# Rotary queries two heads to a tile, latents' casts on another engine, and weight pieces loaded to other places

**Profiler page.** How to read it: one execution, slowest core, us unless ns; L and a number is a source line. 1 busy time by engine, 2 the same in 40 slices (tenths; PEclk the granted TensorE clock), 3 DMA queues, 4 the chain that set the end, 5 groups by cost and what they waited for, 6 DMA issues and landing times.

```text
span 477.1 us, 9217 instructions; the slowest of 8 cores (471.4 to 477.1 us)
## 1 busy us (share of the span) xinstructions
PE 435.7 (91%) x2996; PEld 236.8 (50%) x2996; DVE 316.7 (66%) x515; ACT 247.5 (52%) x385; POOL 100.7 (21%) x198
## 2 busy tenths in 40 slices
PE   0669999999998699999999999999998999999992
PEld 0224556545453356656554344744443556665581
DVE  2248318867766769997337626657857989995486
ACT  0700049421327658887328768131237878885352
POOL 0730020711426112222403000000316122221000
PEclk9969989999999989999999999999999999999997
DMA  6999999997369999999886974244058999999036
GB/s 197 232 167 173 175 178 164 170 193 115 59 106 146 175 172 189 181 194 187 104 141 122 150 140 82 42 128 70 20 89 120 198 188 183 186 189 155 1 132 223
DMA packets 118751, 69.66 MB, mean 146 GB/s; under 512 B 104220, under 2 KB 106908, under 8 KB 117040
## 3 DMA queue, kind: packets, MB, share of 16 engines
q0 software_dynamic: 11760, 32.29, 43.0%
q1 hardware_dynamic: 106512, 36.73, 39.7%
q10 hardware_dynamic: 432, 0.04, 0.1%
HBM read 69.35 MB, written 6.82 MB: 160 GB/s over the span
## 4 chain that ended last, share of the span: by engine, by line
PE 72%; DMA 8%; DVE 6%; issue 4%; POOL 3%; SPq 3%; ACT 2%; DVEq 0%; ACTq 0%; POOLq 0%
PE psS L474 19%; PE psO L623 9%; PE psS L636 8%; PE psS L597 7%; PE psS L602 6%; PE psO L474 5%; PE psS L552 3%; DMA work<-w_mod 3%; DMA work<-work 3%; SPq L1535 3%; DMA xT_s<-xT 2%; PE psS L415 2%; PE psS L330 2%; DVE xT_s L1223 1%; PE psS L544 1%
## 5 line engine op out<-in xcount | busy, mean ns | idle before, releaser
L1179 DVE TENSOR_SCALAR_CACHE_REDUCE work<-psS 128x1536 f32<-128x1536 f32 x64 | 111.8, 1754 | 18.6 <-ACT work L844 7.5
L474 PE MATMUL psS<-hT,ring 128*128 128x512 bf16 x440 | 104.2, 384 | 1.6 <-ACT hT L764 1.2
L844 ACT ACTIVATE work<-work,lowest 128x1536 bf16<-128x1536 f32 x52 | 81.4, 1568 | 5.4 <-DVE work L1179 3.0
L597 PE MATMUL psS<-knT,qnT 128*128 128x512 bf16 x192 | 73.0, 380 | 2.5 <-DVE work L1179 2.0
L602 PE MATMUL psS<-krall,qrT 68*128 68x512 bf16 x192 | 73.1, 381 | 0.0
L474 PEld LDWEIGHTS psS<-hT,ring 128*128 128x128 bf16 x440 | 42.5, 99 | 52.7 <-issue 5.7
L623 PE MATMUL psO<-work,hT 128*128 128x256 bf16 x384 | 48.4, 277 | 4.9 <-DMA work<-work 4.9
L623 PEld LDWEIGHTS psO<-work,hT 128*128 128x128 bf16 x384 | 37.7, 99 | 17.4 <-issue 6.6
L636 PE MATMUL psS<-mixT,ring 128*128 128x512 bf16 x176 | 39.8, 379 | 0.2
L1423 POOL TENSOR_TENSOR work<-work,mixT 128x256 f32<-128x256 f32 x32 | 21.5, 671 | 82.9 <-ACT work L851 82.9
L801 ACT ACTIVATE mixT<-psS,bias 128x512 bf16<-128x512 f32 x13 | 8.4, 690 | 49.6 <-DVE bias L942 41.5
(11 more groups left out here) (201 smaller groups left out, 674.2 us busy)
## 6 DMA issues: line engine op xcount, KB each, us to landing
ring<-w_in POOLq DMA_DIRECT2D x9, 1024.0 KB, 13.9
xT_s<-xT SPq DMA_DIRECT2D x8, 512.0 KB, 10.4
ring<-w_out POOLq DMA_DIRECT2D x4, 1024.0 KB, 10.1
work<-w_mod POOLq DMA_DIRECT2D x13, 256.0 KB, 10.5
mslot<-w_mod POOLq DMA_DIRECT2D x13, 256.0 KB, 13.8
ring<-w_in POOLq DMA_DIRECT2D x4, 512.0 KB, 10.7
ckvT_out<-work SPq DMA_DIRECT2D x4, 512.0 KB, 5.8
ring<-w_mod POOLq DMA_DIRECT2D x8, 256.0 KB, 11.8
```

Of the source, the lines that this page charges most:

```text
L474: ins = e.matmul(psG[b], slot[:, k * w + off:k * w + off + 128], hT[:, k, hsl(half)], start=(k == 0), stop=(k == 7))
L597: e.matmul(psG[b], qnT[h][:, t * 128:(t + 1) * 128], knT[h][:, c * 512:(c + 1) * 512], start=True, stop=False)
L844: e.activation(out=prob[u % 5], in_=ssb[u % 2], func=AF.Exp, scale=-1.0, bias=lowest[:, u % 4:u % 4 + 1], accum_out=sums[:, u % 4:u % 4 + ...
L1179: e.tensor_scalar(out=ssb[u % 2], in0=psS[u % 2][:, :], scalar1=1.0, scalar2=None, op0=ALU.mult, op1=ALU.min, accum_out=lowest[:, u % 4:u ...
```

**Timings so far.**

| what | before |
|---|---|
| time, median of 3 runs (lowest to highest) | 480.0 us (478.86 to 480.3) |
| the profiled execution's own time | 478.75 us |
| its span on the slowest core (of 8: 471.4 to 477.1) | 477.1 us |
| TensorE matmuls busy | 435.7 us (91%) |
| VectorE busy | 316.7 us (66%) |
| ScalarE busy | 247.5 us (52%) |
| GpSimd busy | 100.7 us (21%) |
| share of the last chain: TensorE / DMA / VectorE | 72% / 8% / 6% |

**Task.**

```python
def mixer_layer(x, mod, ...):
    shift, scale, gate = jnp.split(mod, 3, axis=-1)          # mod = silu(c) @ w_mod + b_mod
    h = rmsnorm(x, g_norm) * (1.0 + scale[:, None]) + shift[:, None]
    u = h @ w_in
    cq, ckv_raw, kr, g_mla, px, g_pool, cb, cc, ch, g_conv = jnp.split(u, offs, axis=-1)
    q = (rmsnorm(cq, g_q) @ w_uq).reshape(B, L, MLA_HEADS, QK_DIM)   # 4 heads, 128 + 64 rotary
    q_nope, q_rope = q[..., :NOPE_DIM], q[..., NOPE_DIM:]
    ckv = rmsnorm(ckv_raw, g_kv)
    if rope is not None:
        q_rope = apply_rope(q_rope, cos[:, None], sin[:, None])  # x1 c - x2 s, x2 c + x1 s
        kr = apply_rope(kr, cos, sin)
    # keys and values from the context's latents and these
    kv = (ckv_all @ w_ukv).reshape(B, ckv_all.shape[1], MLA_HEADS, NOPE_DIM + V_DIM)
    attn = mla_attention(q_nope, q_rope, k_nope, kr_all, v)
    pool = pool_mix(px, pool_w, pool_s)
    conv = cb * short_conv(cc * ch, conv_w)
    mixed = jnp.concatenate([silu(g_mla) * attn, silu(g_pool) * pool, silu(g_conv) * conv], axis=-1)
    return x + gate[:, None] * (mixed @ w_out), ckv, kr
```

**Modification.** It does six things. The rotary queries of two heads share one tile: 32 columns of the first halves of both heads, then the second halves, and no extra columns; the rotation is then one product over 128 rows, two over 64 rows with the halves swapped, and two sums of 32 rows to a head. The key's rotation uses the same function. The casts of the normalised latents move from VectorE, in the norms, to ScalarE, behind the key tile ("kn", 2, 0). The convolution's steps follow its "ch" tiles, not its "cb" tiles, and GpSimd's gate product comes at the last "cb" tile. The ramp pieces lie in parts of `work` and are loaded one by one between key tiles, and not all at the first value tile; the transposes of the second and third pair wait until TensorE has taken the pieces under them. Two of the three early "late" pieces are issued at a "cb" tile. The query weights shrink to 2304 columns and the rotary table doubles.

```diff
@@ stage_steps
-        prep.append(("qn" if i % 2 == 0 else "qr", h, half))
+        if i % 2 == 0:
+            prep.append(("qn", h, half))
+        elif h % 2 == 0:
+
+            prep.append(("qr", h // 2, half))
...
-                if kind == "cb" and half == 1:
-                    conv += [("conv", idx, k) for k in range(7)]
+                if kind == "ch" and half == 1:
+                    conv += [("conv", idx, k) for k in range(5)]
@@ build_once
-    din("maskq", (4, T)); din("maskk", (4, NKEY)); din("cs", (128, T)); din("poolA", (128, 2176))
+    din("maskq", (4, T)); din("maskk", (4, NKEY)); din("cs", (128, 2, T)); din("poolA", (128, 2176))
...
-        wq = sb("wq", (128, 3, 1024), BF)
+        wq = sb("wq", (128, 3, 768), BF)
...
-        mramp = [[wq[:, i, 0:1024] for i in range(3)] +
-                 [ring[win_slot(l, 5)][:, i * 1024:(i + 1) * 1024] for i in range(4)] for l in range(DEPTH)]
+        mramp = [work[:, o:o + 512].bitcast(BF) for o in
+                 (W_KR, W_KR + 512, W_RS, W_RS + 512, W_RS + 1024, W_RS + 1536, W_PX + 512)]
@@ scalar, stage
+                        if (h, kb) == (2, 0):
+
+                            for i in range(2):
+                                for s, v in at("act", ("ckvn", l, i), ("v", l - 1, 11) if l else None):
+                                    e.wait_ge(s, v)
+                                e.activation(out=ckvall[:, i, 512:NKEY], in_=ckvT[:, i, :], func=AF.Copy).then_inc(
+                                    sig("a_kv", ("ckvall", l, i)), 1)
@@ vector, rope
-                for out1, rows, name in ((ropeA, slice(0, 64), "a"), (ropeB, slice(64, 128), "b")):
+                for out1, rows, i, part in ((ropeA, slice(0, 128), 0, "a"), (ropeB[0:64, :], slice(64, 128), 1, "b"),
+                                            (ropeB[64:128, :], slice(0, 64), 1, "c")):
...
-                        e.tensor_tensor(out=out1, in0=ps[rows, :], in1=cs[rows, hsl(half)],
-                                        op=ALU.mult).then_inc(sig("d_rope", made + (name,), *free), 1)
+                        e.tensor_tensor(out=out1, in0=ps[rows, :], in1=cs[rows, i, hsl(half)],
+                                        op=ALU.mult).then_inc(sig("d_rope", *made), 1)
...
-                e.tensor_tensor(out=out, in0=ropeA, in1=ropeB, op=ALU.add).then_inc(sig("d_rope", made), 1)
+                for out, r, made in outs:
+                    for low, r1 in ((0, r), (32, 64 + r)):
+                        e.tensor_tensor(out=out[low:low + 32, :], in0=ropeA[r1:r1 + 32, :], in1=ropeB[r1:r1 + 32, :],
+                                        op=ALU.add).then_inc(sig("d_rope", made), 1)
@@ vector, norms
-                    for s, v in at("dve", ("ckvn", l, i), ("v", l - 1, 11) if l else None):
-                        e.wait_ge(s, v)
-                    e.tensor_copy(out=ckvall[:, i, 512:NKEY], in_=ckvT[:, i, :]).then_inc(
-                        sig("d_norm", ("ckvall", l, i)), 1)
@@ gpsimd
-            def load_ramp(l):
-
-                for s, v in at("pool", ("qr", l, 3, 1), ("win used", l, 5)):
-                    e.wait_ge(s, v)
-                for i, (ll, j) in enumerate(ramp_pieces(l)):
-                    e.dma_start(out=mramp[l][i], in_=dr["w_mod"][ll, j]).then_inc(
-                        sig("mramp%d" % i, ("wmod", ll, j), by=16), 16)
+            def load_ramp(l, i):
+
+                for s, v in at("pool", *((("kro", l), ("kr bf", l, 1)) if i < 2 else (("pool", l, 1, 1),) if i == 6 else
+                                         (("cqn", l, 2), ("ckvn", l, 1)))):
+                    e.wait_ge(s, v)
+                ll, j = ramp_pieces(l)[i]
+                e.dma_start(out=mramp[i], in_=dr["w_mod"][ll, j]).then_inc(
+                    sig("mramp%d" % i, ("wmod", ll, j), by=16), 16)
...
-                    elif step == ("v", 0):
-                        load_ramp(l)
-                        if l == 0:
-                            late_pieces(0, 3)
+                    elif step[0] == "kn" and step[2] > 0 and step != ("kn", 0, 1) and step != ("kn", 0, 2):
+
+                        i = 2 * step[1] + step[2] - 1
+                        load_ramp(l, (2, 3, 4, 5, 0, 1)[i - 2])
+                    elif step == ("v", 0) and l == 0:
+                        late_pieces(2, 3)
+                    elif step == ("v", 5):
+                        load_ramp(l, 6)
...
-                    elif step[0] == "conv" and step[2] == 4:
-                        conv_gates(l, step[1])
+                    elif step[:2] == ("win", "cb") and step[3] == 1:
+                        if l == 0 and step[2] == 1:
+                            late_pieces(0, 2)
+                        conv_gates(l, step[2])
@@ sync
-                    for s, v in at("sp", ("exp", l, u), ("Ofull", l, p - 3) if p > 2 else None, ("ckvo", l, 0),
+                    for s, v in at("sp", ("exp", l, u), ("Ofull", l, p - 3) if p > 2 else ("ramp", l, 3 * p - 2) if p else None,
+                                   ("ckvo", l, 0),
```

More of the change, by code:

```diff
@@ L145, in stage_steps @@
     return out + [("mod",) + p for p in pieces]
+QUERIES_LAST = (("qr", 1, 1), ("qn", 3, 1))
 TILE_STEPS = ("win", "px", "v", "pool", "pooly", "kn", "qn", "qr", "mod")
@@ L224, in build_once @@
     din("xT", (D, T)); din("cvec", (128, 8)); din("ctx_ckvT", (DEPTH, 256, 512)); din("ctx_krT", (DEPTH, 64, 512))
-    din("maskq", (4, T)); din("maskk", (4, NKEY)); din("cs", (128, T)); din("poolA", (128, 2176))
+    din("maskq", (4, T)); din("maskk", (4, NKEY)); din("cs", (128, 2, T)); din("poolA", (128, 2176))
     din("convfix", (128, 1)); din("ident", (128, 128))
     din("w_mod", (DEPTH, 24, 128, 1024)); din("b_modT", (128, DEPTH, 24)); din("g_normT", (128, DEPTH, 8))
-    din("w_in", (DEPTH, 128, 8 * IN_W)); din("g_qT", (128, DEPTH, 3)); din("w_uq", (DEPTH, 128, 3072))
+    din("w_in", (DEPTH, 128, 8 * IN_W)); din("g_qT", (128, DEPTH, 3)); din("w_uq", (DEPTH, 128, 2304))
     din("g_kvT", (128, DEPTH, 2)); din("w_ukv", (DEPTH, 128, 2048)); din("pool_w", (DEPTH, 4, 64, 64))
@@ L250, in build_once @@
         pooledT = sb("pooledT", (128, 2, 512), BF)
-        cs = sb("cs_s", (128, T), F32)
-        wq = sb("wq", (128, 3, 1024), BF)
+        cs = sb("cs_s", (128, 2, T), F32)
+        wq = sb("wq", (128, 3, 768), BF)
         wkv = sb("wkv", (128, 2, 1024), BF)
@@ L286, in build_once @@
         rs = [work[:, W_RS + i * 1024:W_RS + (i + 1) * 1024] for i in range(2)]
-        ropeA, ropeB = work[0:64, W_ROPE:W_ROPE + 512], work[0:64, W_ROPE + 512:W_ROPE + 1024]
+        ropeA, ropeB = work[:, W_ROPE:W_ROPE + 512], work[:, W_ROPE + 512:W_ROPE + 1024]
         ssb = [work[:, i * 1536:(i + 1) * 1536] for i in range(2)]
@@ L444, in ramp_piece @@
                 for k in range(8):
-                    ins = e.matmul(psG[7][:, i:i + 1], mramp[l][i][:, k * 128:(k + 1) * 128], scb[:, k:k + 1],
+                    ins = e.matmul(psG[7][:, i:i + 1], mramp[i][:, k * 128:(k + 1) * 128], scb[:, k:k + 1],
                                    start=(k == 0), stop=(k == 7))
-                if i == 6:
-                    ins.then_inc(sig("pe_mod", ("ramp", l)), 1)
+                if i in (1, 4, 6):
+                    ins.then_inc(sig("pe_mod", ("ramp", l, i)), 1)
             def mod_piece(piece):
@@ L841, in exps @@
                                ("rec", l, (u - 4) // 2) if u > 3 else ("rec", l - 1, 15) if l else None,
-                               ("pool", l, 1, 1), ("qr", l, 3, 1), ("st", l, 0)):
+                               ("pool", l, 1, 1), ("qr", l, 1, 1), ("qn", l, 3, 1), ("st", l, 0)):
                     e.wait_ge(s, v)
@@ L975, in scales, with rope @@
                                        op0=ALU.add, op1=ALU.mult).then_inc(sig("d_mod", ("gs", l)), 1)
-            def rope(tile, half, out, made, shift=None):
+            def rope(tile, half, outs, shift=None):
                 ps = psG[banks.of[tile]]
@@ L982, in rope @@
                     e.wait_ge(s, v)
-                roped.append(made)
-                for out1, rows, name in ((ropeA, slice(0, 64), "a"), (ropeB, slice(64, 128), "b")):
-                    free = [("free", tile)] if name == "b" else []
+                roped.append(outs[-1][2])
+                for out1, rows, i, part in ((ropeA, slice(0, 128), 0, "a"), (ropeB[0:64, :], slice(64, 128), 1, "b"),
+                                            (ropeB[64:128, :], slice(0, 64), 1, "c")):
+                    made = [("rope part", tile, part)] + ([("free", tile)] if part == "c" else [])
                     if shift is None:
-                        e.tensor_tensor(out=out1, in0=ps[rows, :], in1=cs[rows, hsl(half)],
-                                        op=ALU.mult).then_inc(sig("d_rope", made + (name,), *free), 1)
-                    else:
[L990 to L993, removed]
+                        e.tensor_tensor(out=out1, in0=ps[rows, :], in1=cs[rows, i, hsl(half)],
```

(42 more changed lines are left out.)

**Outcome.** The edit saved 1.3% of the run time.

The kernel after takes 473.6 us (median of 4 runs, 473.16 to 473.9) against 480.15 us before (one run more than in the table above): a ratio of 0.9867 with a 95% interval from 0.9847 to 0.9888, faster by 6.5 us. The forecast was 471.0 us.

The account below looks back on a forecast made before the run. The prediction took TensorE to set the pace between the context's keys and the attention; 5.2 + 1 (casts) + 1 (scores' start) + 2 (transposes) = 9.2 us saved gave 471.0 us, range 466.0 to 477.5.

Parts of the forecast that it names:

- main term: Between the context's keys and the attention: halving rotary-query tiles from 16 to 8 takes 5.2 us off TensorE's chain.
- Eight rotary tiles fewer take 5.2 us off TensorE's chain: Between the context's keys and the attention, both layers: 8 rotary-query tiles of 0.65 us leave TensorE's chain, 5.2 us.
- VectorE's longer rotations, about 10 us net, are hidden: In both stages: VectorE's about 10 us net extra is nearly all hidden, VectorE being only about two thirds busy.
- Fewer loads in the way of the first transposes: At the attention's start: with most of ten loads issued earlier, about 2 us of TensorE's wait comes back.
- the 4.3 us wait: At the attention's start: TensorE stood 4.3 us for the first transposes, close behind ten loads; about 2 us expected back.
- The gate product behind the loads held the scores' start: At the attention's start: convolution and loads earlier end VectorE's wait for GpSimd; scores start 0.5 us sooner per layer, 1 us.
- Casts out of the way: In layer 0: the latents' casts stood ahead of the eviction TensorE waited for; moving them is worth about 1 us.

**Why the prediction was right in sum and wrong in its main term.**

The main cause of the faster time, as far as one part put back at a time shows it, is that the weight pieces for the attention's first units are now loaded during the stage and no longer just before the first transposes of layer 0's attention. With six of a layer's seven loads put back to the end of the stage and nothing else changed, the kernel took 480.3 us, as much as before; with them early it takes 473.6 us. The paired rotary tiles, which were to bring most of the gain, cost 3.5 us: with one head to a tile (single heads below) and all the rest of the change the kernel took 470.1 us. What is left when both are put back (the convolution's earlier place, the casts, the pieces' new places) is no small part either: that kernel took 473.1 us.

1. *Eight rotary tiles fewer take 5.2 us off TensorE's chain, and VectorE's longer rotations, about 10 us net, are hidden.* This step failed at the word hidden. VectorE's work grew about as forecast (8.8 us), and TensorE did lose the tiles, but it then waited for VectorE: on core 3 for 2.2 us at one bank in the part of layer 0's stage where the rotary tiles are made, 0.9 us in layer 1's, and not at all with one head to a tile. The wait in layer 0 also cost clock: the next projection tile took 3.11 us where others take 1.89, and the granted clock of that stage was 0.97 on four of eight cores, where it was 1.00 on all before. The share that VectorE was busy over a whole stage (two thirds) said nothing of the stretch in which rotations, query copies, projection evictions and the convolution follow each other. There VectorE was busy 9.25 of 10 us (110 to 120 us) and 9.71 of 10 us (120 to 130 us) on core 3 after. An instruction of 32 rows cost it as much as one of 64 or 128 rows, 0.68 us, so cutting a sum in two by rows doubled its price. With two sums to a pair, not four, and one to a key tile, not two (a kernel that leaves out the right partners of the rotation), the time was 470.4 us, which shows that it was the time of the sums.

2. *Even then the tiles do not give 5.2 us.* With two sums to a pair VectorE had less to do than with single heads, and still layer 0's stage was only 0.9 us and layer 1's 0.7 us shorter than with single heads, 1.5 us for 5.2 us of matmuls (differences of medians over the cores). The stages end with TensorE waiting 1.4 and 1.6 us for an eviction that stands behind the convolution on VectorE, where with single heads it does not wait; that TensorE only reaches this eviction sooner with fewer tiles between fits these waits, but was not tried by itself.

3. *Fewer loads in the way of the first transposes: about 2 us.* The mechanism held, and the size was too small. With pairs the early loads are worth 6.7 us (480.3 against 473.6), with single heads 3.0 us (473.1 against 470.1). The forecast counted only part of the 4.3 us wait. It left out what followed: on core 3 the granted clock stood at 0.66 in the five us after the wait before (0.50 with the loads put back, the lower of the two levels, 1.2 GHz), and at 1.00 after. The first pair's values took 2.72 us with late loads and 1.47 us with early ones. It also left out that the slowest core counts: with pairs the mean span over the cores grew by 3.9 us with late loads, and the time by 6.7.

4. *The gate product behind the loads held the scores' start: 0.5 us per layer.* VectorE's wait for GpSimd was 3.1 us in layer 0 and 2.9 us in layer 1 before, and is gone. In layer 1 nothing was gained by that: first scores to first values is 12.3 us before and 12.6 us after. The earlier convolution works at another place: before, TensorE waited 1.1 to 1.2 us in each layer for pooling tiles that VectorE handled behind the convolution. With single heads, putting the convolution's order back brought these waits back, made the stages 1.4 and 1.5 us longer and the kernel 472.1 us against 470.1 us. With pairs it moved the time by 0.4 us, with intervals that overlap, and made the stages shorter, not longer (59.4 us for 61.3, 55.1 us for 55.8): there the early convolution leaves TensorE waiting for the values' tiles (1.4 and 1.6 us on core 3, none and 0.5 us with the order put back).

5. *Casts out of the way: 1 us in layer 0.* The wait they were to remove, for VectorE's eviction behind the first query tile, was 0.4 us on core 3 before. With single heads it is gone, and with the convolution's order put back as well layer 0's stage is 59.6 us against 60.2 us before, so the casts may be worth 0.6 us. In the kernel after, the same wait is 0.7 us. There VectorE starts the key's rotation late, having waited 3.4 us for the doubled rotary table on core 3, and the rotation is longer; which of the two leaves the wait was not tried.

That the total was near was luck: the term that was too large and the term that was too small lay on opposite sides. 5.2 us forecast for the pairs came out as minus 3.5 us, 2 us forecast for the loads as 3.0 to 6.7 us. The parts do not simply add: late loads cost 3.0 us with single heads and 6.7 us with pairs. The traces show a part of the difference: with pairs five cores waited 2.1 to 3.1 us for the first transposes and all five lost clock behind the wait; with single heads all eight waited 0.8 to 2.4 us, but only one, the slowest, lost clock. Why the waits differ stays open. What remains of the gain with single heads and late loads (473.1 us against 480.2 us before) is seen in the traces as 2.0 us and 1.5 us in the stages, where the convolution's place is worth 1.4 and 1.5 us and the casts perhaps 0.6 us, as 2.3 us up to layer 0's first values and 1.1 us behind them; these last two, with fewer loads in one batch and the clock kept on seven cores, were not separated further.

**What to carry to other kernels.**

Read the helper engine's busy time in the stretch where the new work lands and not over the stage, and count its instructions: on VectorE here a sum on 32 rows took what a product on 128 rows took, 0.68 us, so packing that saves matmuls but splits sums by rows can lose. Loads that nothing needs yet are better issued well ahead of transfers that TensorE waits for: here such a wait at the head of the values cost the wait, 2.7 us on core 3, and 1.25 us more in the first pair's values at the lower clock behind it. When a change has several parts, put each back alone: here the kernel without the paired tiles is the fastest of all those that compute the whole result. And when parts depend on each other, put them back in pairs too: the same loads were worth 6.7 us with one kind of tile and 3.0 us with the other.

**What the runs showed of the hardware that was not expected.**

A sum on VectorE with both inputs in SBUF was held up while GpSimd ran a product. The instructions of the sums after, on core 3 (durations in ns, shortest, median, longest):

```profile
L1014 DVE TENSOR_TENSOR qrT<-work x32: 678/681/2504, 96.1 to 341.7; 32x512 bf16<-32x512 f32 x32
```

The longest took 2.50 us, beside a GpSimd product of 2.33 us, where the median is 0.68 us. The longest sum before took 1.97 us. The Trainium skill's page "SBUF — State Buffer", section "SBUF: two separate sides", says that a GpSimd instruction that reads SBUF and a VectorE instruction with two SBUF inputs take a shared pair of ports as an exclusive lock, held for a whole instruction; the trace agrees, with about 1.8 us lost by one sum. In the kernel's time it was worth little here: with the convolution's order put back no rotary sum took over 0.69 us on any core, TensorE's long wait still was 1.9 us and the kernel took 473.2 us, against 473.6 us.

The same late loads did not hurt every core: with them put back, three cores of eight went from the first scores to the first values in 12.3 to 12.6 us and five in 14.6 to 15.6 us. The slowest core decides: the mean span over the cores rose by 3.9 us, the time by 6.7 us.
